# Transposed V tracked in six groups, transposed in another order, and PSUM banks for the fills chosen by longest disuse

### Which function is being tuned?

```python
h = rms_norm(x, norm_mix_pre[l])
z = h @ w_in[l]
u_a, v_a, q, k, v_b, g_a, g_b = jnp.split(z, IN_SPLITS, axis=-1)
...
for window, dilation in ((128, 1), (512, 4), (2048, 16)):
    o, l = dilated_window_attention(q, k, v, slopes, window, dilation)   # causal, ALiBi bias
    ...
w = jax.nn.softmax(jnp.stack(lses, axis=-1), axis=-1)
o = jnp.stack(outs, axis=-1).astype(jnp.float32)
return jnp.einsum('bshdp,bshp->bshd', o, w).astype(q.dtype)
```

### What does the change do?

Each `vaug` gets six names in place of one, one for each group of eight blocks, and its readers and writers list the group they touch. The transposes of V are issued in another order: group (dilation 1, first half), both halves of dilation 16, both halves of dilation 4, and last the second half of dilation 1, with numbers 0.5, 1.5, 2.5, 3.5, 5.5 and 7.5 in place of 0.5 to 5.5. `fbank` gives the bank that was taken longest ago, of banks 0 and 1, or of 0, 1, 6 and 7 where the fill's number is 1.5 to 4 (before: 1.5 up to below 5).

```diff
@@ -277,8 +277,9 @@
 
 
     load("sp", ident[:], ident_d[:, :], "ident")
+    VA = [[f"vaug{i}_{c}" for c in range(6)] for i in range(2)]
     for i in range(2):
-        S.op("pool", lambda e, i=i: e.memset(vaug[i][:, :, 64:128], 1.0), reads=[], writes=[f"vaug{i}"])
+        S.op("pool", lambda e, i=i: e.memset(vaug[i][:, :, 64:128], 1.0), reads=[], writes=VA[i])
 
     def p1_sq(i):
         b = i % 8
@@ -310,10 +311,13 @@
 
     pctr = [0]
     head = [False]
+    used = {0: 0, 1: 0, 6: 0, 7: 0}
 
     def fbank():
+        pk = min((0, 1, 6, 7) if head[0] else (0, 1), key=lambda b: used[b])
         pctr[0] += 1
-        return (0, 6, 1, 7)[pctr[0] % 4] if head[0] else pctr[0] % 2
+        used[pk] = pctr[0]
+        return pk
 
     def proj(hp, j, w, later=None):
         d = hp % 2
@@ -357,9 +361,9 @@
         o = vaug[d][:, b0:b0 + 8, :].rearrange("p b (s c) -> p b s c", s=3)[:, :, 0:3:2, :]
         i = pbf.rearrange("p (a h d) -> p a h d", a=8, h=2)
         if hp == 7 and half == 0:
-            S.op("act", lambda e: e.activation(out=o, in_=i, func=AF.Copy), reads=[], writes=[PK[pk], f"vaug{d}"])
+            S.op("act", lambda e: e.activation(out=o, in_=i, func=AF.Copy), reads=[], writes=[PK[pk], VA[d][2 * p + half]])
         else:
-            S.op("dve", lambda e: e.tensor_copy(out=o, in_=i), reads=[], writes=[PK[pk], f"vaug{d}"])
+            S.op("dve", lambda e: e.tensor_copy(out=o, in_=i), reads=[], writes=[PK[pk], VA[d][2 * p + half]])
 
     def vraw(n, hf):
         pk = fbank()
@@ -445,7 +449,7 @@
             es(k)
         gs[0] += len(pend)
         while fill and fill[0][0] <= kmax:
-            head[0] = 1.5 <= fill[0][0] < 5
+            head[0] = 1.5 <= fill[0][0] <= 4
             fill.pop(0)[1]()
         head[0] = False
         for es, em, ep, k, n in pend:
@@ -461,7 +465,8 @@
         d = hp % 2
         jobs = make_jobs()
         nj = len(jobs)
-        fill = [(k, lambda p=i // 2, h=i % 2, hp=hp: vtr(hp, p, h)) for i, k in enumerate((0.5, 1.5, 2.5, 3.5, 4.5, 5.5))]
+        fill = [(k, lambda p=p, h=h, hp=hp: vtr(hp, p, h))
+                for k, p, h in ((0.5, 0, 0), (1.5, 2, 0), (2.5, 2, 1), (3.5, 1, 0), (5.5, 1, 1), (7.5, 0, 1))]
         if hp < 7:
             pj = [(j, w) for j in (1, 0, 2) for w in range(4)]
             fill += [(t, lambda j=j, w=w, hp=hp: proj(hp + 1, j, w)) for t, (j, w) in zip((0, 1, 2, 3, 4, 5, 7, 9, 11, 13, 15, 17), pj)]
@@ -539,7 +544,7 @@
                         T = PT2[r // 4]
                         mm(ac.rearrange("p (a r i) -> p a r i", a=4, r=16)[:, :, r, :], lw(32 + r),
                            T[:, 512 * h + 128 * (r % 4) + 32 * n:512 * h + 128 * (r % 4) + 32 * n + 32], r == 0, False,
-                           [f"vaug{d}", f"PTs{r // 4}"], [ack], False)
+                           [VA[d][(32 + r) // 8], f"PTs{r // 4}"], [ack], False)
                 np_ = len(J["parts"])
                 for i, (kb, nq, col) in enumerate(J["parts"]):
                     q0, nn = (kb + 1, 1) if nq == -1 else (kb, nq)
@@ -548,7 +553,7 @@
                     else:
                         o = ac.rearrange("p (a m c i) -> p a m c i", a=4, m=4, c=4)[:, :, :, kb // 4, :]
                     mm(o, lw(16 * J["p"] + kb), J["pt"][:, 512 * h + col:512 * h + col + 128 * nn], False, True,
-                       [f"vaug{d}", J["ptk"]], [ack], i == np_ - 1)
+                       [VA[d][(16 * J["p"] + kb) // 8], J["ptk"]], [ack], i == np_ - 1)
                 if last:
                     sl = slice(512 * n, 512 * n + 512)
                     vr_, dr_ = slice(64 * h, 64 * h + 64), slice(64 - 64 * h, 128 - 64 * h)
@@ -571,8 +576,8 @@
 
         for k in range(nj):
             if hp == 7 and k == 1:
-                S.alias([f"vr{i}" for i in range(4)], ["vaug0"])
-                S.alias([f"wua{i}" for i in range(8)], ["QT0", "KT0", "vaug0"] + [f"wqkv0{j}" for j in range(3)])
+                S.alias([f"vr{i}" for i in range(4)], VA[0])
+                S.alias([f"wua{i}" for i in range(8)], VA[0] + ["QT0", "KT0"] + [f"wqkv0{j}" for j in range(3)])
                 for i in range(8):
                     load("pool", wua[:, i, :, :].rearrange("p k c -> p (k c)"), wu_d[i], f"wua{i}")
             if 1 <= hp < 7 and k == 2:
@@ -592,9 +597,9 @@
 
 
     GC = lambda n: gcs[n // 8][:, n % 8, :]
-    S.alias([f"gc{n}" for n in range(8)], ["QT1", "KT1", "vaug1"] + [f"wqkv1{j}" for j in range(3)])
+    S.alias([f"gc{n}" for n in range(8)], VA[1] + ["QT1", "KT1"] + [f"wqkv1{j}" for j in range(3)])
     S.alias([f"ya{c}_{w}" for c in range(8) for w in range(4)],
-            ["vaug1", "VT", "EBh0", "EBh1", "PT0"] + [f"Et{i}" for i in range(NET)])
+            VA[1] + ["VT", "EBh0", "EBh1", "PT0"] + [f"Et{i}" for i in range(NET)])
     PTK = [f"PT{i}" for i in range(NPT)] + [f"PTs{i}" for i in range(4)]
     S.alias(["wsTf", "maskt", "onesf", "BS", "wsn0", "wsn1", "tmpm0", "tmpm1"], PTK)
     load("sp", wsTf[:], wsT_d[:, :, :], "wsTf")
```

### What does the profiler show before the change?

How to read it: one execution, slowest core, us unless ns; L and a number is a source line. 1 busy time by engine, 2 the same in 40 slices (tenths; PEclk the granted TensorE clock), 3 DMA queues, 4 the chain that set the end, 5 groups by cost and what they waited for, 6 DMA issues and landing times.

```text
span 1234.9 us, 23134 instructions; the slowest of 8 cores (1231.5 to 1234.9 us)
## 1 busy us (share of the span) xinstructions
PE 1183.3 (96%) x8072; PEld 606.6 (49%) x8203; DVE 564.8 (46%) x971; ACT 544.3 (44%) x910; POOL 152.6 (12%) x207
## 2 busy tenths in 40 slices
PE   6899999999999999999999999999999999999997
PEld 3455655565566445544444444444444444444443
DVE  3656766676677867723223354400560046103303
ACT  4565776666687553221212464420552055204411
POOL 2100000000010547621100000000000101010100
PEclk8999999999999999999999999999999999999999
DMA  9521532431134579499972223625363536353741
GB/s 241 133 49 40 107 55 44 81 70 37 30 62 83 103 105 136 86 178 135 128 107 35 89 82 107 234 72 202 120 226 132 204 120 199 117 193 135 245 152 69
DMA packets 37106, 146.39 MB, mean 119 GB/s; under 512 B 5120, under 2 KB 5376, under 8 KB 28288
## 3 DMA queue, kind: packets, MB, share of 16 engines
q0 software_dynamic: 21504, 104.87, 37.4%
q1 hardware_dynamic: 15488, 40.03, 10.7%
HBM read 165.85 MB, written 25.17 MB: 155 GB/s over the span
## 4 chain that ended last, share of the span: by engine, by line
PE 87%; DVE 5%; issue 3%; ACT 2%; DMA 2%; DVEq 0%; SPq 0%; ACTq 0%; POOLq 0%
PE pss L259 36%; PE psc L259 27%; PE psa L259 21%; PE psa L353 2%; DVE sb_PT L519 2%; ACT sb_Et L498 1%; DMA sb_xt<-x 1%; DMA sb_wqkv<-w_qkv 1%; DVE sb_vaug L362 1%; DVE sb_VT L339 0%; DVE sb_bst L621 0%; DVE sb_ybT L568 0%; ACT sb_junk L288 0%; DVE sb_acc L559 0%; PE pss L304 0%
## 5 line engine op out<-in xcount | busy, mean ns | idle before, releaser
L498 ACT ACTIVATE sb_Et<-pss 128x1024 bf16<-128x1024 f32 x144 | 139.7, 1015 | 50.8 <-PE pss L259 34.8
L976 DVE TENSOR_TENSOR sb_hT<-sb_hT 128x512 bf16<-128x512 bf16 x128 | 50.8, 421 | 231.9 <-ACT sb_hT L974 231.9
L259 PE MATMUL psa<-sb_hT,sb_wqkv 128*128 128x512 bf16 x516 | 125.1, 382 | 12.7 <-DVE sb_vaug L362 3.8
L519 DVE TENSOR_TENSOR sb_PT<-sb_Et,sb_EBh 128x512 bf16<-128x512 bf16 x208 | 84.8, 422 | 24.8 <-ACT sb_Et L498 12.9
L764 ACT ACTIVATE sb_sg<-pss,sb_bg 128x512 f32<-128x512 f32 x50 | 34.4, 687 | 137.2 <-PE pss L259 126.3
L259 PE MATMUL pss<-sb_hT,sb_wg 128*128 128x512 bf16 x407 | 93.9, 379 | 0.5
L259 PE MATMUL pss<-sb_w2b,sb_hT 128*128 128x512 bf16 x283 | 84.6, 379 | 0.3
L777 DVE SCALAR_TENSOR_TENSOR sb_sg<-sb_sg,psc 128x512 f32<-128x512 f32 x50 | 34.4, 688 | 109.4 <-PE psc L259 109.4
L259 PEld LDWEIGHTS psa<-sb_hT,sb_wqkv 128*128 128x128 bf16 x552 | 49.3, 98 | 64.8 <-issue 14.3
L259 PE MATMUL pss<-sb_h2T,sb_w1b 128*128 128x512 bf16 x342 | 78.7, 379 | 0.5
L259 PE MATMUL psc<-sb_PT,sb_vaug 128*128 128x128 bf16 (+1 forms) x752 | 67.9, 232 | 0.4 <-DVE sb_PT L519 0.3
(11 more groups left out here) (201 smaller groups left out, 1938.9 us busy)
## 6 DMA issues: line engine op xcount, KB each, us to landing
sb_w1b<-w_bf POOLq DMA_DIRECT2D x23, 1024.0 KB, 6.9
sb_mgw<-w_bf POOLq DMA_DIRECT2D x21, 1024.0 KB, 7.1
sb_w2b<-w_bf POOLq DMA_DIRECT2D x18, 1024.0 KB, 6.6
w_bf<-w POOLq DMA_DIRECT2D x16, 1024.0 KB, 15.4
sb_xt<-x SPq DMA_DIRECT2D x16, 512.0 KB, 11.6
sb_denbc<-sb_lden SPq DMA_DIRECT2D x64, 128.0 KB, 2.3
sb_xo<-x SPq DMA_DIRECT2D x16, 512.0 KB, 6.2
sb_wqkv<-w_qkv POOLq DMA_DIRECT2D x24, 256.0 KB, 6.6
```

The costliest lines, as they stand in the source:

```text
L259: S.op("pe", lambda e: e.matmul(out, lhsT=lhsT, rhs=rhs, start=start, stop=stop, skip_group_check=True), reads=reads, writes=writes, signa ...
L498: S.op("act", lambda en: en.activation(out=e[:], in_=pS[:], func=AF.Exp), reads=[], writes=sk + [ek])
L519: S.op("dve", lambda en, h=h, eb2=eb2: en.tensor_tensor(out=v3(pt)[:, h, :].rearrange("p (a q) -> p a q", q=256), in0=v3(e)[:, h, :].rearr ...
L976: S.op("dve", lambda e, fb=fb: e.tensor_tensor(out=hid[:, fb, :], in0=hid[:, fb, :], in1=hid[:, fb, :], op=ALU.mult), reads=[], writes=[f" ...
```

### What were the times without the change?

| | |
|---|---|
| time, three runs | 1236.28, 1237.54 and 1341.39 us, median 1237.54 us |
| the profiled execution: its time, and its span on the slowest core | 1236.43 us, 1234.9 us |
| TensorE matmul (PE) busy | 1183.3 us, 96% of the span |
| VectorE (DVE) and ScalarE (ACT) busy | 564.8 us (46%) and 544.3 us (44%) |
| granted TensorE clock over the cores | 0.993 to 0.996 |
| chain that ended last | PE 87%, DVE 5%, issue 3%, ACT 2%, DMA 2% |

### Did it help?

Run time went down by 1.4%.

The kernel took 1218.33 and 1218.87 us, against 1235.06 to 1237.54 us before: 0.9857 of the time, 95% interval 0.9828 to 0.9885, which is 17.7 us less (14.2 to 21.3 us). Two more executions (1443.97 and 1444.96 us), in which the cores of one die ran at a granted clock of 0.81 to 0.83, are left out, as is 1341.39 us of before.

The account below looks back on a forecast made before the run. The prediction took TensorE to bound the kernel, attention included. It summed 7.9 us of sums' waits plus 3 us of bank waits minus 2 us taken back, about 9 us off 1237.5 us: 1228.5 us, between 1222 and 1236 us.

Parts of the forecast that it names:

- TensorE bounds the kernel: Whole kernel, attention included: TensorE busy 96% of the span, so only its stops for a vaug copy or bank can pay.
- The sums' wait for the last V group: Fourth step of each head pair: sums wait for the last V group's copy; seven waits, all 7.9 us to go.
- the first sums read groups made two steps earlier: Attention after the change: first sums read groups made two steps earlier; later groups are copied a step before their first reader.
- The waits for banks: Projections waiting for vaug copies, 3.8 us, transposes for projection copies, 2.7 us; longest disuse removes about half, 3 us.
- The steps with only two banks: Attention steps with only banks 0 and 1: some bank waits remain despite longest disuse; no separate size given.
- The 2 us taken back: ScalarE and VectorE lose the pause in which they caught up; small waits now show, 2 us off the gain.
- The way to the other side: Early steps: projection copies queue behind two exponentials; two 0.9 us waits in eight pairs, 14 us, about 1243 us; chance not given.
- within 2%: Whole kernel time: change within 2%, chance 0.95; faster by over 2% 0.03, slower by over 2% 0.02.

### Why was the prediction right about the mechanism and too small in size?

The main cause of the measured gain is that TensorE, which sets the end, no longer stands still in the attention for copies out of PSUM. The pauses of before come to 16.6 us on one core: 9.2 us of weighted sums waiting for a V copy, 6.8 us of fills (transposes of V and projections) waiting for a PSUM bank, 0.6 us of sums waiting for the copy of a result. After, none of them is in the trace, and the attention is 16.9 us shorter, of 17.7 us measured. With names and order but the old bank count the kernel gained 13.5 us, and with the bank rule alone 5.1 us.

What failed is the size of the terms in the sum, the bank waits first: they were put at 3 us and 6.8 us went. Step by step:

- That TensorE bounds the kernel and the pauses are worth their length was right. On one core TensorE was busy for 1193.0 us before and 1193.5 us after, while its span fell from 1231.5 to 1216.8 us.
- The sums' wait for the last V group was forecast to go wholly, 7.9 us. The mechanism was right and the term too small. The pause comes eight times, once in each pair of heads, and is 9.2 us; the eighth, 1.4 us, stands in the waits under ScalarE's work on the denominators, which the sums don't read. With one name for each group, in the old order, 5.8 us of such pauses stayed (4.9 us gained in the whole kernel); the new order alone doubled their number (3.2 us lost); only with both did they go. The forecast had the first sums read groups made two steps earlier; one of the three is made only one step earlier, which changed nothing.
- The waits for banks: "Longest disuse should take away about half, 3 us". Here the sum failed. All 6.8 us went. The halving rested on no row. The bank rule alone takes away all of them on that core; the new order, with the old bank count kept, takes away the 4.1 us behind V copies and leaves three waits for a K copy, 2.7 us. The steps with only two banks, where some waits were to remain, show none.
- The 2 us taken back for small waits on ScalarE and VectorE were wrong. In the attention after, only 1.3 us of waits are left, and 1.0 us of those were there before. Something of this kind showed only with the bank rule alone, where 1.8 us came back behind the attention.
- The way to the other side, two new bank waits of 0.9 us in each pair, didn't occur. No fill waits for a bank in the trace after.
- The time was forecast at 1228.5 us with 1222 as the lower end and came to 1218.6 us. Of the 9.9 us between, 1.3 us are missing from the sums, 3.8 us from the banks, 2 us were taken back and 0.6 us overlooked, together 7.7 us. Another 1.2 us come from the start: the forecast went down from 1237.5 us, and the runs that the result is set against have a mean of 1236.3 us. The last 1 us lies inside the interval. That the change lies within 2% was right.

### What carries over to other kernels?

Where one engine sets the end and its work is in program order, the pauses of that engine add up, and removing them paid their whole length here, where the other engines had room (46 and 44% busy). So go through all of its waits, and give a wait whose booked releaser isn't an input to the input that ended just before it. A dependence tracked for a whole buffer makes a reader wait for the part written last, and a writer for the writer before it, even on another engine. Finer names and an order of writing by first use belong together: alone the names gained 4.9 us and the order lost 3.2 us, and together they gained 13.5 us, of which 4.1 us are bank waits that the order took away. Where a pool of banks changes its size over time, choose by when a bank was last used and not by a count, which can give the same bank twice where the pool changes.

### What did the runs show of the hardware that had not been expected?

The granted clock fell inside the attention in one kernel. With the bank rule alone, TensorE stood still for 1.72 us in the last pair of heads on every core; on four cores the granted clock of the matmuls after it then fell to 0.50 (1.2 GHz) and rose again within 6 us, and the attention took 1.6 us longer than on the other four, which kept 1.00. Before, the longest pause at that place was 1.42 us, and the attention showed 1.00 on all cores. What decided between the two groups isn't shown.

Apart from that the stage repeats closely from core to core: the whole attention took between 332.6 and 332.7 us on all eight cores before, while the parts ahead of it, which wait for loads, let it start between 60.5 and 63.7 us. So a difference of 3 us in this stage can be read from the cores of one profile, though the whole time's interval is wider than that. How well it repeats from one execution to the next isn't shown.
